# The retention input projection of a hybrid decoder trunk: 2x2 blocks of the weights and tokens, seven block products in place of eight

## The edit

The first 688 tokens of the input (two chunks) are cut into 2x2 blocks: feature tiles 0 to 3 or 4 to 7, chunk 0 or 1. The weights of a pair of output tiles are cut in the same way: output tile, and feature tiles 0 to 3 or 4 to 7. Seven block products (`M1` to `M7`, 12 matmuls each) on sums of blocks make the four output blocks, where eight would without the sums. The third chunk is computed in the ordinary way, in two segments of 24 matmuls (`STD0`, `STD1`), the second of them ahead of the last product `M3`.

The sums of input blocks are made once, by VectorE in the second pass of `chain`, in the place of the residual, which is stored to HBM beside the first pass (`xs`) and loaded again at step 2 of `retention`. The sums of weight blocks are made per pair by GpSimd; ScalarE makes the hi halves of eight blocks of 512 columns, VectorE the lo halves, and VectorE adds the products up in five additions, from three accumulators that are extended in place. The outputs are stored in chunks of 344 columns. The loop over the pairs is unrolled, and the first head's rotation is spread over pairs 1 to 8.

```diff
+def pair_views(k, hi, lo):
+    t1 = (hi[:, 0:4, CH:2 * CH], lo[:, 0:4, CH:2 * CH])
+    t2 = (k.x_halves[:, 0:4, 2 * CH:NT], k.x_halves[:, 4:8, 2 * CH:NT])
+    t4 = (k.y_halves[:, 0:4, :], k.y_halves[:, 4:8, :])
+    return t1, t2, t4
+def quarter(k, row, col):
+    return k.x[:, 4 * row:4 * row + 4, CH * col:CH * col + CH]
+SEG_STD0, SEG_M1, SEG_M4, SEG_M2, SEG_M6, SEG_M5, SEG_M7, SEG_STD1, SEG_M3, SEGS = range(10)
+HALF_A11, HALF_A12, HALF_A22, HALF_S2, HALF_S1, HALF_S3, HALF_A21, HALF_S4, HALVES = range(9)
+def linear(k, w, w0, n_tiles, hi, lo, funcs, out, next_weights, beside):
...
+        a11, a12, a22, a21 = ((words(2 * j), words(2 * j + 1)) for j in range(4))
+        s2, s3 = ((words(8 + 2 * j), words(9 + 2 * j)) for j in range(2))
+        s1_s4 = (words(12), last_half[:, :])
...
+        m1_copy, u2, u3, o_std0 = (k.x[:, 4 + j, CH:2 * CH] for j in range(4))
+        o11, o12, o21, o22 = (k.x[:, j, CH:2 * CH] for j in range(4))
+        o_std1 = k.x[:, 4, 0:CH]
+        A, B, D_, E, F0, F1 = (ps[:, j, 0:CH] for j in range(6))
...
+        FREE = {HALF_A11: (1, SEG_M1), HALF_A12: (1, SEG_M2), HALF_A22: (1, SEG_STD1), HALF_S2: (1, SEG_M6),
+                HALF_S1: (1, SEG_M3), HALF_S3: (1, SEG_M7), HALF_A21: (1, SEG_STD1), HALF_S4: (0, SEG_M5)}
...
+            def sums(i):
+                for u in range(2):
+                    pool.wait_ge(loaded[u], 16 * (i + 1) + 16 * seen[u])
+                n = 4 * i
+                if i:
+                    pool.wait_ge(lo_done, nth[i - 1, HALF_S1])
+                pool.tensor_tensor(f1, r21, r22, ALU.add).then_inc(s_done, 1)
+                if i:
+                    pool.wait_ge(lo_done, nth[i - 1, HALF_S2])
+                pool.wait_ge(s_done, n + 1)
+                pool.tensor_tensor(f2, f1, r11, ALU.subtract).then_inc(s_done, 1)
+                if i:
+                    pool.wait_ge(lo_done, nth[i - 1, HALF_S3])
+                pool.tensor_tensor(f3, r11, r21, ALU.subtract).then_inc(s_done, 1)
+                if i:
+                    pool.wait_ge(lo_done, nth[i - 1, HALF_S4])
+                pool.wait_ge(s_done, n + 2)
+                pool.tensor_tensor(f4, r12, f2, ALU.subtract).then_inc(s_done, 1)
+            later = beside(pool, (st_std0, st_std1, st11, st12, st21, st22))
+            for i in range(P):
+                sums(i)
+                later(i)
...
+            def low(i, h):
+                dve.wait_ge(hi_done, nth[i, h])
+                dve.tensor_tensor(four(split[h][1]), whole[h], four(split[h][0]).bitcast(f32), ALU.subtract).then_inc(lo_done, 1)
...
+            def add_u2(i):
+                dve.wait_ge(mm_done, SEGS * i + SEG_M6 + 1)
+                dve.wait_ge(copy_done, i + 1)
+                if i:
+                    dve.wait_ge(out12, i)
+                dve.tensor_tensor(u2, B, m1_copy, ALU.add).then_inc(u2_done, 1)
+            def add_u3(i):
+                dve.wait_ge(mm_done, SEGS * i + SEG_M7 + 1)
+                if i:
+                    dve.wait_ge(out21, i)
+                dve.tensor_tensor(u3, B, m1_copy, ALU.add).then_inc(u3_done, 1)
+            def add_22(i):
+                out_free(i, st22)
+                dve.wait_ge(u3_done, i + 1)
+                dve.tensor_tensor(o22, E, u3, ALU.add).then_inc(out22, 1)
+            def add_21(i):
+                out_free(i, st21)
+                dve.tensor_tensor(o21, u3, D_, ALU.subtract).then_inc(out21, 1)
+            def add_12(i):
+                out_free(i, st12)
+                dve.wait_ge(mm_done, SEGS * i + SEG_M3 + 1)
+                dve.wait_ge(u2_done, i + 1)
+                dve.tensor_tensor(o12, E, u2, ALU.add).then_inc(out12, 1)
...
+            def high(i, h):
+                if h in SUM_OF:
+                    act.wait_ge(s_done, 4 * i + SUM_OF[h])
+                else:
+                    u = h == HALF_A21 or h == HALF_A22
+                    act.wait_ge(loaded[u], 16 * (i + 1) + 16 * seen[u])
+                back, seg = FREE[h]
+                if i >= back:
+                    act.wait_ge(mm_done, SEGS * (i - back) + seg + 1)
+                act.copy(four(split[h][0]), whole[h]).then_inc(hi_done, 1)
+            def evacuate(i, seg, dst, src, stored, done):
+                act.wait_ge(mm_done, SEGS * i + seg + 1)
+                if i:
+                    act.wait_ge(stored, 16 * i)
+                act.activation(dst, src, AF.Silu if silu(i) else AF.Copy).then_inc(done, 1)
+            def gate(i, o, made, done):
+                if silu(i):
+                    act.wait_ge(made, i + 1)
+                    act.activation(o, o, AF.Silu).then_inc(done, 1)
...
+            for i in range(P):
+                evacuate(i, SEG_STD0, o_std0, F0, st_std0, out_std0)
+                act.wait_ge(mm_done, SEGS * i + SEG_M1 + 1)
+                if i:
+                    act.wait_ge(u3_done, i)
+                act.copy(m1_copy, A).then_inc(copy_done, 1)
+                if i == 0:
+                    act.wait_ge(t3_lo, 1)
+                evacuate(i, SEG_M2, o11, A, st11, out11)
+                if i + 1 < P:
+                    high(i + 1, HALF_A11)
+                    high(i + 1, HALF_A12)
+                high(i, HALF_S4)
+                gate(i, o22, out22, act22)
+                gate(i, o21, out21, act21)
+                if i == 0:
+                    act.wait_ge(t4_lo, 1)
+                evacuate(i, SEG_STD1, o_std1, F1, st_std1, out_std1)
+                if i + 1 < P:
+                    high(i + 1, HALF_A22)
+                    high(i + 1, HALF_S2)
+                gate(i, o12, out12, act12)
+                if i + 1 < P:
+                    for h in (HALF_S1, HALF_S3, HALF_A21):
+                        high(i + 1, h)
...
-            def body(i, first, us):
-                for u in us:
-                    pe.wait_ge(lo_done[u], i + 1)
-                    if not first:
-                        pe.wait_ge(evac_done[u], i)
-                    for c in range(NCH):
-                        for kt in range(KT):
-                            o, a, b = ps[:, 3 * u + c, 0:CH], kt * 128, kt * 128 + 128
-                            h, l = hi[:, kt, c * CH:c * CH + CH], lo[:, kt, c * CH:c * CH + CH]
-                            pe.matmul(o, w_hi[:, u, a:b], h, start=(kt == 0), stop=False)
-                            pe.matmul(o, w_hi[:, u, a:b], l, start=False, stop=False)
-                            last = pe.matmul(o, w_lo[:, u, a:b], h, start=False, stop=(kt == KT - 1))
-                    last.then_inc(mm_done[u], 1)
+            def product(o, ws, xs, first, final, more=False):
+                for t in range(4):
+                    a, b = 128 * t, 128 * t + 128
+                    pe.matmul(o, ws[0][:, a:b], xs[0][:, t, :], start=first and t == 0, stop=False, skip_group_check=more)
+                    pe.matmul(o, ws[0][:, a:b], xs[1][:, t, :], start=False, stop=False, skip_group_check=more)
+                    last = pe.matmul(o, ws[1][:, a:b], xs[0][:, t, :], start=False, stop=final and t == 3,
+                                     skip_group_check=more)
+                return last
+            std_top = (hi[:, 0:4, 2 * CH:NT], lo[:, 0:4, 2 * CH:NT])
+            std_bottom = (hi[:, 4:8, 2 * CH:NT], lo[:, 4:8, 2 * CH:NT])
+            for i in range(P):
+                pe.wait_ge(lo_done, nth[i, HALF_A11])
+                if i:
+                    pe.wait_ge(out_std0, i)
+                product(F0, a11, std_top, True, False)
+                pe.wait_ge(lo_done, nth[i, HALF_A12])
+                product(F0, a12, std_bottom, False, True).then_inc(mm_done, 1)
+                if i:
+                    pe.wait_ge(out11, i)
+                product(A, a11, b11, True, True).then_inc(mm_done, 1)
+                pe.wait_ge(lo_done, nth[i, HALF_A22])
+                if i:
+                    pe.wait_ge(out21, i)
+                else:
+                    pe.wait_ge(t4_lo, 1)
+                product(D_, a22, t4, True, True).then_inc(mm_done, 1)
+                pe.wait_ge(copy_done, i + 1)
+                product(A, a12, b21, False, True, more=True).then_inc(mm_done, 1)
+                pe.wait_ge(lo_done, nth[i, HALF_S2])
+                if i:
+                    pe.wait_ge(u3_done, i)
+                product(B, s2, t2, True, True).then_inc(mm_done, 1)
+                pe.wait_ge(lo_done, nth[i, HALF_S1])
+                if i:
+                    pe.wait_ge(out12, i)
+                product(E, s1_s4, t1, True, True).then_inc(mm_done, 1)
+                pe.wait_ge(lo_done, nth[i, HALF_S3])
+                pe.wait_ge(u2_done, i + 1)
+                if i == 0:
+                    pe.wait_ge(t3_lo, 1)
+                product(B, s3, t3, False, True, more=True).then_inc(mm_done, 1)
+                pe.wait_ge(lo_done, nth[i, HALF_A21])
+                if i:
+                    pe.wait_ge(out_std1, i)
+                product(F1, a21, std_top, True, False)
```

(218 more changed lines are left out.)

34 lines of the change are left out of this document (9 added, 25 removed).

## What the kernel has to compute

```python
C_SIZES = (RET_HEADS * RET_DK, RET_HEADS * RET_DK, RET_WIDTH, RET_WIDTH)   # 1024, 1024, 2048, 2048
...
def c_mixer(h, pos, s0, w_in, norm_g, w_out):
    b, t, _ = h.shape
    q, k, v, z = split_last(h @ w_in, C_SIZES)
    q = rotary(q.reshape(b, t, RET_HEADS, RET_DK).astype(jnp.float32), pos)
    k = rotary(k.reshape(b, t, RET_HEADS, RET_DK).astype(jnp.float32), pos) * (RET_DK ** -0.5)
    v = v.reshape(b, t, RET_HEADS, RET_DV).astype(jnp.float32)
    o, s_new = retention_chunked(q, k, v, s0.astype(jnp.float32), min(RET_CHUNK, t))
    o = rms_norm(o, norm_g.astype(jnp.float32)).reshape(b, t, RET_WIDTH).astype(h.dtype) * jax.nn.silu(z)
    return o @ w_out, s_new.astype(s0.dtype)
...
        x = x + y
```

## Where the time went without the edit

| what | value |
|---|---|
| median of 3 runs | 2988.72 us (2986.27 to 2994.8) |
| span of the profiled execution | 2988.1 us |
| TensorE matmul busy | 2748.3 us, 92% of the span |
| TensorE weight load busy | 2391.3 us, 80% |
| VectorE, ScalarE, GpSimd busy | 1478.6, 879.6, 576.2 us |
| first and last matmul start of `linear` | 1735.8 and 2190.2 us |
| HBM read and written | 378.83 and 112.78 MB |

### One profiled run, no edit

How to read it: one execution, slowest core, us unless ns; L and a number is a source line. 1 busy time by engine, 2 the same in 40 slices (tenths; PEclk the granted TensorE clock), 3 DMA queues, 4 the chain that set the end, 5 groups by cost and what they waited for, 6 DMA issues and landing times. The chain is left out here.

```text
span 2988.1 us, 45425 instructions
## 1 busy us (share of the span) xinstructions
PE 2748.3 (92%) x17159; PEld 2391.3 (80%) x17159; DVE 1478.6 (49%) x2308; ACT 879.6 (29%) x1526; POOL 576.2 (19%) x544
## 2 busy tenths in 40 slices
PE   7999999977987899899889999999979999998898
PEld 7988888733443898899659999999967779998667
DVE  5366678778547776450525121111138973350533
ACT  5311111345666111331233100001124442331241
POOL 0001222222231222220022040000026622220020
PEclk9999999899998999899989999999989999999999
DMA  7477989787515711413652132222258873314641
GB/s 269 144 250 271 342 322 342 245 254 225 158 33 181 218 36 29 146 52 111 219 187 68 62 123 92 85 106 85 92 171 281 275 241 104 104 60 150 201 163 64
DMA packets 281699, 489.98 MB, mean 164 GB/s; under 512 B 43065, under 2 KB 152250, under 8 KB 281154
## 3 DMA queue, kind: packets, MB, share of 16 engines
q1 hardware_dynamic: 262210, 420.66, 42.9%
q0 software_dynamic: 15120, 51.46, 4.9%
q10 hardware_dynamic: 4176, 15.32, 1.3%
HBM read 378.83 MB, written 112.78 MB: 165 GB/s over the span
## 5 line engine op out<-in xcount | busy, mean ns | idle before, releaser
L612 PE MATMUL ps<-in_hi,w_halves 128*128 128x344 f32 x1536 | 501.6, 327 | 31.8 <-DVE in_lo L547 31.8
L614 PE MATMUL ps<-in_hi,w_halves 128*128 128x344 f32 x1536 | 495.7, 323 | 0.0
L613 PE MATMUL ps<-in_lo,w_halves 128*128 128x344 f32 x1536 | 495.6, 323 | 0.0
L612 PEld LDWEIGHTS ps<-in_hi,w_halves 128*128 128x128 f32 x1536 | 293.6, 191 | 37.1 <-DVE in_lo L547 36.0
L307 PE MATMUL ps<-in_hi,w_halves 128*128 128x344 f32 x960 | 307.9, 321 | 4.9 <-DVE w_halves L272 4.9
L308 PE MATMUL ps<-in_lo,w_halves 128*128 128x344 f32 x960 | 307.2, 320 | 0.0
L309 PE MATMUL ps<-in_hi,w_halves 128*128 128x344 f32 x960 | 307.1, 320 | 0.0
L613 PEld LDWEIGHTS ps<-in_lo,w_halves 128*128 128x128 f32 x1536 | 293.2, 191 | 1.1
L614 PEld LDWEIGHTS ps<-in_hi,w_halves 128*128 128x128 f32 x1536 | 293.5, 191 | 0.0
L413 POOL TENSOR_TENSOR w_halves<-w_raw,w_halves 128x1024 fp32r<-128x1024 f32 x60 | 146.8, 2451 | 733.0 <-ACT w_halves L475 733.0
L1652 PE MATMUL ps<-in_hi,wv_hi 128*128 128x344 f32 x696 | 227.8, 327 | 2.1 <-DVE wv_lo L1500 2.1
(11 more groups left out here) (377 smaller groups left out, 5415.3 us busy)
## 6 DMA issues: line engine op xcount, KB each, us to landing
k_pages<-in_cache_k SPq DMA_DIRECT2D x256, 256.0 KB, 4.7
v_pages<-in_cache_v POOLq DMA_DIRECT2D x160, 256.0 KB, 5.5
v_pages<-in_cache_v SPq DMA_DIRECT2D x96, 256.0 KB, 3.0
w_raw<-in_w_c SPq DMA_DIRECT2D x48, 512.0 KB, 4.5
in_raw<-og SPq DMA_DIRECT2D x120, 172.0 KB, 3.5
cc<-stage SPq DMA_DIRECT2D x40, 516.0 KB, 2.8
kq_raw<-in_w_mem SPq DMA_DIRECT2D x32, 512.0 KB, 4.2
w_words<-in_mem_k SPq DMA_DIRECT2D x16, 1024.0 KB, 5.9
```

Of the source, the lines that this page charges most:

```text
L612: pe.matmul(acc(n), w_hi[:, t, a:b], h, start=(kt == 0), stop=False)
L613: pe.matmul(acc(n), w_hi[:, t, a:b], l, start=False, stop=False)
L614: last = pe.matmul(acc(n), w_lo[:, t, a:b], h, start=False, stop=(kt == KT - 1))
```

## Expected

TensorE was taken to bound `linear`, busy throughout at full clock; 2988.7 - 37.7 (matmuls saved) + 1 (handoffs) + 4 (reload stall) = 2956 us, between 2948 and 2974.

## On the chip

New time over old: 0.9891, so faster.

| | kernel before | with the change |
|---|---|---|
| median of the timed runs | 2987.64 us (2986.27 to 2994.8, 4 runs) | 2955.93 us (2952.76 to 2962.23, 4 runs) |
| span of the profiled execution | 2988.1 us | 2960.4 us |
| matmul instructions | 17159 | 16919 |
| first to last matmul start of the projection | 1735.8 to 2190.5: 454.7 us | 1735.9 to 2153.2: 417.3 us |
| from there to the first matmul of the output projection | 278.5 us | 287.9 us |

The ratio after to before is 0.9891, with a 95% interval of 0.9875 to 0.9907: 27.8 to 37.3 us less. In the two profiled executions the projection gives 37.4 us and the retention stage takes 9.4 us back, 28.0 us together, against 27.7 us between the spans. The changed kernel's profile is of the slowest of its four runs (2962.23 us). The projection starts at the same time in both, to 0.1 us.

The account below looks back on a forecast made before the run.

Parts of the forecast that it names:

- 240 matmuls at 0.1569 us are worth 37.7 us: Projection (`linear`): 132 matmuls per pair of output tiles instead of 144, over 20 pairs, save 37.7 us if TensorE stays dense.
- The work of the helpers, VectorE, ScalarE and GpSimd, fits into the 20.7 us of a pair: Projection, per pair: VectorE 7.8 us, ScalarE some 8, GpSimd four sums of 1.23 plus 4.4 of rotation in eight pairs.
- Each buffer handed from one engine to another has at least one product of 1.9 us between release and use: Projection, extended accumulators and sums awaiting freed buffers: less than 0.1 us lost per pair, 1 us in all.
- The forecast's way to the other side: Projection: three handoffs per pair late by 0.8 us each, 48 us of stalls, about 3003 us; slower was given 0.04.
- The sums of input blocks, made in the chain of two passes ahead, fall into idle time: In `chain`, ahead of the projection: the added terms fall into idle time of VectorE; no cost in the sum.
- The reload of 4.2 MB costs 4 us of stall in the retention stage: In `retention`: residual reload takes 15 us at 288 GB/s, in the queue of state and value loads; 4 us of stall.

## Review

### Why the prediction was right, and the term that was not

The prediction was 2956 us with a range of 2948 to 2974, and 2955.93 us was measured. The main cause is the one forecast: 12 of 144 matmuls per pair of output tiles are no longer issued, and TensorE, which sets the pace of the projection, stays dense: the projection took 417.3 us in place of 454.7.

- *240 matmuls at 0.1569 us are worth 37.7 us.* Right: 37.4 us were measured. With one unused block product of 12 matmuls added to each pair of the changed kernel, and all else kept, it took 454.2 us again and the whole 2996.69 us: the gain is the count, and neither the unrolled loop nor the smaller operations around it.
- *The work of the helpers, VectorE, ScalarE and GpSimd, fits into the 20.7 us of a pair.* Right. VectorE is busy 8.7 us per pair (174.82 / 20) where the forecast said 7.8: it reckoned 0.65 us for a split of 512 columns, and these took 0.80 to 0.88 us in the mean. ScalarE is busy 6.8 us; the forecast said 8, though its own price of 1.0 ns per column gives 6.5. GpSimd is busy 7.1 us (forecast 4.9, and 4.4 more in eight of the twenty pairs, so 6.7 in the mean). After the first split weights TensorE waits for none of them.
- *Each buffer handed from one engine to another has at least one product of 1.9 us between release and use, for 0.5 us of work, and less than 0.1 us per pair is lost.* The loss was right: nothing. The reason was too easy for one handoff. Between the block product M7 and the last product lie two dependent additions of 0.52 us each, and only the ordinary segment of 24 matmuls (3.8 us) covers them. With that segment put behind the last product, TensorE waited 36.7 us in 20 pairs, the granted clock fell in places, and the kernel took 3008.6 us, slower than before the change. The forecast's way to the other side, three handoffs per pair late by 0.8 us each and about 3003 us, was real in kind, as one handoff late by 1.83 us; the order chosen shuts it out.
- *The sums of input blocks, made in the chain of two passes ahead, fall into idle time.* Right: no cost shows. From the first matmul of that chain (the program's second) to the first of the projection it took 192.5 us before and 192.9 us after; with the eighth product, the split reload and the changed order it took 192.0, 191.9 and 192.0 us.
- *The reload of 4.2 MB costs 4 us of stall in the retention stage.* This is the term that was mis-sized: the stage took 9.4 us longer (278.5 to 287.9 us). The forecast priced it by bandwidth, 15 us of transfer into a stage with little slack. What happened is one wait of 10.2 us: the reload took 18.1 us to land, and the state store issued behind it on the same queue took 18.9 us and held a buffer that ScalarE needed, for which TensorE waited in turn. With the same bytes loaded in eight parts over 22 steps that wait was gone, and the stage took 281.0 us, 2.5 us more than before the change.

The missed 5 us do not show in the total, because the timed runs of one kernel differ by more (2952.76 to 2962.23 us). By the stages alone 28.0 us were gained; the interval of the ratio runs from 27.8 to 37.3 us. The agreement to 0.1 us is therefore luck; the projection's 37.4 us are not.

The Trainium skill ("DMA: Bandwidth & Descriptors", section "Queues, rings and completion order") says that each DMA engine consumes the descriptors of a ring in their order. The trace agrees as far as it goes: the state store behind the reload landed after 18.9 us, where the median of these stores is 4.2 us. It does not show that the order alone did it, since the DMA engines were 97% busy in those 20 us.

### What to carry to other kernels

Where one engine is dense for the whole of a stage, count its instructions and multiply by the pitch that the trace shows; then list each handoff of the new order, with the number of instructions that stand between release and use, against the sum of dependent operations in between. A bulk load that nobody needs soon is not free: it can hold up a smaller transfer that somebody does need. Cut into parts of the size of the transfers it shares the queue with (0.5 MB), and spread over the steps, the load here went with a stage 2.5 us longer than before in place of 9.4 us.

### What the runs showed of the hardware that was not expected

VectorE operations with two inputs in SBUF stretched while GpSimd computed. Two consecutive steps of the retention stage in the changed kernel, VectorE's addition of 128x128, first with GpSimd's product beside it, then without:

```profile
2198.51 1.33 POOL L3256 TENSOR_TENSOR w_words<-w_words 128x516 f32<-128x516 f32 x1
2198.75 1.25 DVE L3656 TENSOR_TENSOR w_words<-w_words 128x128 f32<-128x128 f32 x1
...
2205.01 0.29 DVE L3656 TENSOR_TENSOR w_words<-w_words 128x128 f32<-128x128 f32 x1
```

In the projection the splits of 128x512 took 0.68 us at least and up to 2.38 us, while the additions that read one input from PSUM stayed between 0.502 and 0.518 us. The Trainium skill ("GPSIMD Engine Reference", section "1. Specifications") says that GpSimd shares its SBUF interfaces with VectorE, in contention with VectorE instructions of two SBUF inputs; these durations agree.

Waits of some 1.8 us, once per pair, cost more than their length: with 36.7 us of waits the projection grew by 49.4 us. Of the 12.7 us between them, 20 x 0.16 = 3.3 us are only how waits are counted (from a matmul's end, 0.32 us after its start, where the next start is due after 0.157 us). The granted clock was 0.97 in the mean over the stage, for 0.99 without these waits, with stretches at 0.85 and 0.93 of the full 2.4 GHz clock among those at 1.00; no run measured its part by itself. TensorE was busy at 1.2 GHz for 22.7 us of this stage and for 5.0 us of the stage without the waits. By an estimate from these two, half of the difference, 8.8 us, went to the lower clock, which is most of the 9.4 us that are left.
